# Attention's beginning reordered: weight splits between the tiles of keys and values, and values in banks of their own

**Trace summary.** The page is one execution under the profiler, slowest core; times in us unless marked ns, Lnnn a source line. Parts: engine busy times, 40 slices in busy tenths (PEclk is TensorE's granted clock), DMA queues, the critical chain, the costliest instruction groups (busy, mean ns, idle before and its releaser), DMA issues.

```text
span 682.2 us, 9044 instructions; the slowest of 8 cores (669.6 to 682.2 us)
## 1 busy us (share of the span) xinstructions
PE 635.9 (93%) x3456; PEld 479.6 (70%) x3456; DVE 358.1 (52%) x626; ACT 313.5 (46%) x607; POOL 144.8 (21%) x142
## 2 busy tenths in 40 slices
PE   4899997999999778989989989899999999999997
PEld 3787997999999566768778777899983333444432
DVE  4437266768788426493683775556540243642111
ACT  5477474666776415453553543556640212441100
POOL 0414401000000352450540720135440110100000
PEclk9999997999999899999999989999999999999887
DMA  8998473675777120202201206589989989999990
GB/s 257 336 307 263 151 218 110 197 206 194 209 196 212 35 89 1 62 1 61 63 1 61 62 1 177 182 261 316 289 298 341 311 271 299 344 343 314 343 328 24
DMA packets 36811, 131.95 MB, mean 193 GB/s; under 512 B 4128, under 2 KB 4384, under 8 KB 36768
## 3 DMA queue, kind: packets, MB, share of 16 engines
q1 hardware_dynamic: 36768, 131.37, 60.7%
HBM read 130.83 MB, written 0.52 MB: 193 GB/s over the span
## 4 chain that ended last, share of the span: by engine, by line
PE 69%; DVE 13%; ACT 7%; DMA 4%; issue 4%; SPq 2%; POOL 0%; DVEq 0%; ACTq 0%
PE bank L1619 16%; PE bank L1960 12%; PE bank L1623 8%; PE bank L1640 6%; PE bank L1642 5%; PE bank L1641 5%; PE bank L1945 4%; DMA raw_a<-in_ckv 4%; DVE low_a L1040 3%; PE bank L1949 2%; PE bank L2006 2%; DVE mx L1321 2%; ACT high_a L640 1%; ACT sq_raw L670 1%; SPq L478 1%
## 5 line engine op out<-in xcount | busy, mean ns | idle before, releaser
L1040 DVE TENSOR_TENSOR low_a<-raw_a,high_a 128x1024 fp32r<-128x1024 f32 x104 | 134.1, 1306 | 70.8 <-ACT high_a L640 70.4
L640 ACT ACTIVATE high_a<-raw_a 128x1024 fp32r<-128x1024 f32 x110 | 113.9, 1053 | 46.4 <-DMA raw_a<-in_wo 22.2
L1619 PE MATMUL bank<-xq,high_a 128*128 128x384 f32 x320 | 97.7, 371 | 0.8 <-DVE low_a L1040 0.8
L1623 PE MATMUL bank<-xq,low_a 128*128 128x192 f32 x320 | 78.3, 255 | 0.0
L1619 PE MATMUL bank<-qn,high_a 128*128 128x384 f32 x256 | 74.2, 361 | 0.0
L1623 PE MATMUL bank<-qn,low_a 128*128 128x192 f32 x256 | 62.1, 252 | 1.0 <-DVE qn L1040 1.0
L1619 PEld LDWEIGHTS bank<-xq,high_a 128*128 128x128 f32 x320 | 61.4, 192 | 1.5 <-DVE low_a L1040 1.0
L1623 PEld LDWEIGHTS bank<-xq,low_a 128*128 128x128 f32 x320 | 62.1, 195 | 0.0
L1640 PE MATMUL bank<-high_a,c_hi 128*128 128x512 f32 x128 | 52.6, 411 | 3.5 <-DVE kr_l L1040 2.2
L1642 PE MATMUL bank<-high_a,c_lo 128*128 128x512 f32 x128 | 51.1, 399 | 0.0
L1641 PE MATMUL bank<-low_a,c_hi 128*128 128x512 f32 x128 | 51.0, 399 | 0.0
(11 more groups left out here) (269 smaller groups left out, 1220.6 us busy)
## 6 DMA issues: line engine op xcount, KB each, us to landing
raw_c<-in_bin SPq DMA_DIRECT2D x34, 512.0 KB, 8.6
raw_a<-in_gate SPq DMA_DIRECT2D x32, 512.0 KB, 4.4
raw_a<-in_wo SPq DMA_DIRECT2D x32, 512.0 KB, 6.0
raw_b<-in_bin SPq DMA_DIRECT2D x30, 512.0 KB, 9.2
raw_c<-in_wob SPq DMA_DIRECT2D x20, 512.0 KB, 11.2
raw_a<-in_qup SPq DMA_DIRECT2D x12, 512.0 KB, 4.3
raw_b<-in_wob SPq DMA_DIRECT2D x12, 512.0 KB, 17.6
raw_a<-in_ckv SPq DMA_DIRECT2D x10, 512.0 KB, 11.2
```

Source lines behind the costliest of these rows:

```text
L640: return nc.scalar.activation(dst, src, ACT.Copy)
L1040: return nc.vector.tensor_tensor(dst, src, high.bitcast(F32), ALU.subtract)
L1619: return nc.tensor.matmul(dst[:, 0:2 * WIN].rearrange("p (a w) -> p a w", a=2), w_hi[:, cols], both, start=first, stop=last)
L1623: return nc.tensor.matmul(dst[:, 0:WIN], w_lo[:, cols], highs, start=False, stop=False)
```

**Old kernel.**

| | us |
|---|---|
| median of the runs | 678.58 |
| the runs | 677.87, 678.58, 701.12 |
| profiled execution, its own time | 683.95 |
| its span (first to last instruction of the slowest core, core 1) | 682.2 |
| spans of cores 0 to 7 | 680.0, 682.2, 673.1, 676.5, 675.0, 669.6, 672.3, 678.8 |

**Reference program.**

```python
def mla_mixer(h, cos, sin, w_in, g_qa, w_q_up, g_kva, w_kv_up, g_qn, g_kn, w_o):
    ...
    q = (rms_norm(c_q, g_qa) @ w_q_up).reshape(B, S, MLA_HEADS, MLA_QK)
    kv = (rms_norm(c_kv, g_kva) @ w_kv_up).reshape(B, S, MLA_HEADS, MLA_NOPE + MLA_V)
    k_nope, v = jnp.split(kv, [MLA_NOPE], axis=-1)
    ...
    q = rms_norm(q, g_qn)
    k = rms_norm(k, g_kn)
    ...
    o = dense_causal_attention(q, k, v).reshape(B, S, MLA_WIDTH)
    return (o * jax.nn.silu(gate)) @ w_o
```

**Modification.** Four things are done at attention's beginning. The values of group 0 go to banks 2 to 5, one for each tile. The second half of the gate moves: its scaling behind `qsum`, its tanh between the second and third tile of `keys(0)` on ScalarE, its product behind DVE's third sum; each head then waits only for the half of the gate that it needs. The transposes of `qsum` move from ahead of the second to ahead of the third tile, and `kr_mean`, which occupied bank 7, is read at gate chunk 13. Head 0's transposes move from behind `values(0)` to behind its third tile.

In the heads' loop the split per head is left out. The units of the next group (or, at the end, of the output projection) are split in `keys` and `values`: on ScalarE behind tiles 0 and 2, on DVE behind the sums of tiles 0 and 2 or the copies of tiles 1 and 3. Heads 14 and 15 keep a split each.

```diff
-        def value_bank(t):
-            return bank[7 * (1 - t % 2)]
+        def value_bank(g, t):
+            return bank[2 + t] if g == 0 else bank[7 * (1 - t % 2)]
...
-        def end_head(h):
-
-            return unit("kup", 0) + 6 + h
+        def end_keys(g, t):
+
+            return unit("vup", 2 * g) + t // 2 + 1
+
+        def end_values(g, t):
+
+            return unit("vup", 2 * g) + 2 + t // 2 + 1
...
             head_pair_rotated(PAIRS_A - 1)
-            gate_tanh(1)
 
             def keys(g):
 
                 for t in range(TT):
+                    if g == 0 and t == 2:
+                        gate_tanh(1)
                     tile_ready(act, "kup", s_k, g, t)
                     copy(k_tok[:, t, :], key_bank(g, t)[:, :])
                     if g or t:
                         act.wait_ge(s_kss, TT * g + t)
                     square(k_sq[:, :], key_bank(g, t)[:, :]).then_inc(s_kc, 1)
+                    if g and t % 2 == 0:
+                        splits(end_keys(g, t))
...
                     tile_ready(act, "vup", s_v, g, t)
-                    copy(v_tok[:, t, :], value_bank(t)[:, :]).then_inc(s_va, 1)
-
-            splits(end_head(-1) - 1)
+                    copy(v_tok[:, t, :], value_bank(g, t)[:, :]).then_inc(s_va, 1)
+                    splits(end_values(g, t))
+
+            splits(unit("vup", 0) + 2)
             act.wait_ge(s_cl, KL)
             act.wait_ge(s_ql, A_HEADS)
             keys(0)
-            splits(end_head(-1))
             values(0)
-            act.wait_ge(s_rqn, 1)
             keys_high(0)
...
             keys_high(1)
+            act.wait_ge(s_rqn, 1)
             for h in range(A_HEADS):
...
-                splits(end_head(h))
+                if h >= A_HEADS - 2:
+                    splits(unit("wo", 2) + h - A_HEADS + 3)
...
+                if j == 13:
+                    dve.wait_ge(s_krsum, 1)
+                    nc.vector.tensor_scalar(kr_mean[:, :], bank[7][:, 0:TT], 1.0 / QK, EPS, ALU.mult, ALU.add)
...
-            gate_scaled(1)
             rotate(PAIRS_A - 1)
...
-            gate_silu(1)
 
             def keys(g):
...
+                    if g == 0 and t == 2:
+                        gate_silu(1)
+                    if g and t % 2 == 0:
+                        splits(end_keys(g, t))
...
                 for t in range(1, TT, 2):
+                    if g == 0 and t == 3:
+                        keys_low(0)
                     tile_ready(dve, "vup", s_v, g, t)
-                    nc.vector.tensor_copy(v_tok[:, t, :], value_bank(t)[:, :]).then_inc(s_vd, 1)
...
+                    nc.vector.tensor_copy(v_tok[:, t, :], value_bank(g, t)[:, :]).then_inc(s_vd, 1)
+                    splits(end_values(g, t - 1))
...
-            splits(end_head(-1) - 1)
+            gate_scaled(1)
+            splits(unit("vup", 0) + 2)
...
             keys(0)
-            splits(end_head(-1))
             values(0)
-            keys_low(0)
-            dve.wait_ge(s_rqn, 1)
...
-                dve.wait_ge(s_gate, 2)
+                dve.wait_ge(s_gate, 1 + h // (KD // 2))
...
-                splits(end_head(h))
+                if h >= A_HEADS - 2:
+                    splits(unit("wo", 2) + h - A_HEADS + 3)
...
-                    elif t == 1:
+                    elif t == 2 and g == 0:
+                        pe.wait_ge(s_kc, 1)
                         pe.wait_ge(s_qsc, 1)
...
             def values(g):
                 def free(t):
-                    if t < 2:
-                        pe.wait_ge(s_kc, TT * g + TT - (1 - t if g else 0))
-                        if t == 1 and g:
+                    if g == 0:
+                        if t == 0:
+                            pe.wait_ge(s_pd, N_WO)
+                        elif t == 2:
+                            pe.wait_ge(s_rot, PAIRS_A)
+                    elif t < 2:
+                        pe.wait_ge(s_kc, TT * g + TT - (1 - t))
+                        if t == 1:
                             pe.wait_ge(s_kd, A_GRP * g + 3)
...
-                tokens_group("vup", s_v, g, free, value_bank)
+
+                def after(t):
+                    if g == 0 and t == 2:
+                        key_transposes(0)
+                tokens_group("vup", s_v, g, free, lambda t: value_bank(g, t), after)
...
             keys(0)
             values(0)
-            key_transposes(0)
             pe.wait_ge(s_ql, A_HEADS)
```

More of the change, by code:

```diff
@@ L1296, in values @@
                 for t in range(1, TT, 2):
+                    if g == 0 and t == 3:
+                        keys_low(0)
                     tile_ready(dve, "vup", s_v, g, t)
-                    nc.vector.tensor_copy(v_tok[:, t, :], value_bank(t)[:, :]).then_inc(s_vd, 1)
-            dve.wait_ge(s_krsum, 1)
-            nc.vector.tensor_scalar(kr_mean[:, :], bank[7][:, 0:TT], 1.0 / QK, EPS, ALU.mult, ALU.add)
+                    nc.vector.tensor_copy(v_tok[:, t, :], value_bank(g, t)[:, :]).then_inc(s_vd, 1)
+                    splits(end_values(g, t - 1))
             dve.wait_ge(s_qs, Q_CHUNKS)
@@ L1350, in _ @@
             keys_low(1)
+            dve.wait_ge(s_rqn, 1)
             for h in range(A_HEADS):
@@ L1770, in _, with tokens_group @@
                 query_sums(i)
-            def tokens_group(name, signal, g, free, dst):
+            def tokens_group(name, signal, g, free, dst, after=lambda t: None):
                 rs = [unit(name, 2 * g + i) for i in range(2)]
@@ L1785, in tokens_group @@
                         mm.then_inc(signal, 1)
+                    after(t)
             def keys(g):
@@ L1817, in key_transposes @@
                     pe.wait_ge(s_kd, h)
-                if h == 0 or h % A_GRP == 3:
+                if h % A_GRP == 3:
                     pe.wait_ge(s_vd, 2 * (h // A_GRP) + 2)
```

**Outcome.** Faster: a run takes 3.3% less time than it did.

The changed kernel ran in 656.49, 657.74, 659.05 and 731.43 us, median 658.39; the kernel before, beside it, in 677.87, 678.58, 684.45 and 701.12, median 681.52. The ratio is **0.967** (95% interval 0.958 to 0.976). The ratios here leave out executions in which one die was held at a lower clock, such as 731.43 and 701.12. Predicted were 657.6 us, in a range from 651 to 667, reckoned from the 678.58 of the first three runs before.

What follows compares the result with a forecast made beforehand. TensorE, busy for 93% of the span, was taken as the bound, leaving its stops and slow matmuls to win. 10.4 + 2.5 + 1.6 + 5.7 + 0.8 = 21.0 us took the median 678.58 to 657.6, range 651 to 667.

Steps and rivals of the forecast that it cites:

- A: Attention's beginning, first keys to first scores: 25.0 us against 35.40, so 10.4 us gained; bounds 7 and 10.8.
- B: First scores to the second tile of the next keys: 2.5 us gained; bounds 0 and 3.5.
- C: Eight slow matmuls after the stop in the next keys return to full clock: 1.6 us gained; bounds 0 and 1.6.
- D: Heads 2 to 13, two stops repeated three times: 1.9 us gained a group, 5.7 in all; bounds 0 and 8.6.
- Rival 1: Only the beginning gains, POOL's scaling sets the steady groups' stops: 15.3 us gained, 663.3 us; chance 0.18.
- E: The tail, the stop before head 15's scores goes: 0.8 us gained; bounds 0 and 1.2.
- Rival 2: Key factors come late inside values: 3 us late gives 663.8 us, 6 late gains 9.3, giving 669.3; chance 0.14.
- Rival 3: The weight stream (DMA) sets the kernel's end, so the end would stay: 678 us; chance 0.04.
- Rival 4: Slower, as the clock falls in a denser attention: at a granted 0.81, 45 us longer, 703 us; chance 0.04.

Runs made afterwards that it cites:

- e8: Changed kernel with POOL computing the power for the first group's key factors twice; first keys to tables' transposes 196.06 us against 194.25, ratio 0.969 to kernel before.
- e1: Changed kernel with splits back in the heads' loop, one per head (new beginning alone); first keys to tables' transposes 205.19 us, ratio 0.984 to kernel before.
- e7: Changed kernel with the gate's second half ahead of keys again, on ScalarE and DVE; first keys to tables' transposes 195.27 us, ratio 0.969 to kernel before.
- e12: Changed kernel with the transposes of `qsum` ahead of the second tile again; first keys to tables' transposes 194.29 us, ratio 0.966 to kernel before.
- e4: Changed kernel with ScalarE signalling each high part separately, so DVE starts `k_lo` sooner; first keys to tables' transposes 193.59 us, ratio 0.965 to kernel before.
- e5: Kernel with `k_lo` started sooner, plus the gated product ahead of the reciprocals; first keys to tables' transposes 188.46 us, ratio 0.962 to kernel before.
- e2: Kernel before with only the splits moved between tiles of keys and values; first keys to tables' transposes 205.65 us against 216.85, ratio 0.986.
- e3: Kernel before plus 34 unread matmuls ahead of four waits at attention's beginning; first keys to tables' transposes 213.90 us against 216.85, ratio 0.994.
- e9: The changed kernel itself, run again for direct comparison; first keys to tables' transposes 194.25 us, ratio 0.966 to kernel before.
- e6: Changed kernel with head 0's transposes behind the fourth tile of values again; first keys to tables' transposes 196.43 us, ratio 0.975 to kernel before.

**Why the prediction was right, and where its steps were not.**

- **A, 10.4 against 10.77.** The 3.67, 1.27, 0.88 and 2.65 are gone, as said; that the values' own banks took the 1.27 and the 0.88 is read from this, as no run changes the banks alone. The margin at head 0's transposes, 0.2 us by the prediction, was no margin (e8). But its terms were wrong twice, in opposite directions. The 3.89 for the power had a DVE split beside it; with none it takes 2.90. And a `kr_s` priced at 1.05 took 2.03, beside the split at 240.13. The second is the collision that the prediction allowed up to 0.7 for; it measured 0.98. In both cases POOL's instruction started 0.1 us behind a split (at 239.06 and 240.13) and took 0.98 or 0.99 longer than alone. The Trainium skill (SBUF — State Buffer, Who interferes with whom) says that the later of two such instructions waits out the other, and both rows agree; the loss of 1.2 by that rule did not come, for POOL had won as much at the power. e1 shows it the other way round: it has the new beginning, but the split stands beside the power, and there the power takes 3.89 again and `kr_s` 1.05 (rows below). That `qsum` was helped by two moves, each enough or nearly so, the prediction did not part (e7, e12).
- **B and C, 2.5 and 1.6 against 2.44 and 1.61.** B came out by errors that cancel. The 2.25 stop went to 0.68, not to 1.0; a stop of 0.61 for `kr_s` (at 264.34 before), which the prediction does not name, went too; and one of 0.74 before head 1's scores is new. The stops together are 1.44 shorter, not 1.25, and the other 1.0 are slow matmuls, priced at 1.2.
- **D, 1.9 a group against 1.62 (half of 3.25).** The first stop fell from 0.78 to 0.53, the second from 2.07 to 0.62. What is late next was not named for these groups: DVE waits for `kr_h` before it begins `k_lo` (e4), and its low half of the gated result lies beside POOL's scaling (e5). Rival 1 falls with e1 and e2.
- **E and the third group: the step that missed.** 1.9 + 0.8 were forecast, 4.53 came. In the kernel before the matmuls from 397.67 to 400.65 stepped by 0.43 behind the third 2.07 stop, where the prediction priced the stops alone: 1.6 us of the stretch, which is what 22.60 stands above 21.0; the other differences cancel (A 0.37 and this part 0.23 more, the two groups 0.55 less). On core 1 there were none behind the same stops of the first two groups; on core 6 it was the first group's stop that had them; and on cores 0 and 5 neither these nor those of C were there.
- **What the clock gave.** With the prediction's 2.3 us in A (2.24 in e3), 1.0 in B, and 1.6 in C and 1.6 here, about 6.5 of core 1's 22.6 us are matmuls back at full pace, and some 16 are stops. TensorE's busy time in the stretch agrees roughly: 193.31 us before, 186.37 after, 6.9 less.
- **Rivals 2, 3 and 4.** No stop for the key factors shows in the changed kernel; the end moved along, so the weight stream did not set it; and attention ran at a clock of 1.00. The median of 658.39, so near 657.6, is partly luck: core 1's stretch won 1.6 more than forecast, and what stands behind it differs by 7.4 us between the two profiles, as it does between executions of the changed kernel (238.0 here, 246.1 in e9). Rival 2's second sum, 9.3, is a slip: it takes 6 off A for 6 us late, where the first takes 3.4 for 3; by the same count it is 8.9. Nothing hangs on it.

DVE and POOL in e1 (core 2):

```profile
235.72 1.23 DVE L1041 TENSOR_TENSOR low_a<-raw_a,high_a 128x1024 fp32r<-128x1024 f32 x1
235.81 3.89 POOL L529 TENSOR_TENSOR rk<-k_mean,minus_half 128x16 f32<-128x16 f32 x1 [2.13 <-DVE k_mean L1290]
...
240.79 1.05 POOL L597 TENSOR_TENSOR kr_s<-kr_tok,rk 128x512 f32<-128x512 f32 x1
```

**What to carry to other kernels.**

Price a stop with the slow matmuls behind it: look at the step from one matmul to the next after each stop, in every repeat of a loop. When work is moved off a critical engine, ask what it then runs beside: here subtractions on DVE and POOL's work delayed each other by 1 to 2 us, and low halves made 0.6 us sooner lengthened a steady group until the order kept the two apart. Read an edit of a few us by the stretch it touches, not by the kernel's time, when the kernel's end runs at a clock that differs from execution to execution.

**What the runs showed of the hardware that was not expected.**

**Stops of one size are not always followed by slow matmuls.** On the cores shown, steps of 0.43 us came behind 3.67, 2.65, 2.25 and the third 2.07 in the kernel before, behind 3.67 and 2.65 in e2, behind 2.20 and the third 2.07 in e1, and in e3 behind 2.21 and the first 2.07 and not the later two; none came behind 2.59 in e6 and 2.10 in e8. In one execution of one program the cores differ too: e6's stretch is 196.3 to 196.4 us on five cores and 197.6 on three. Over all eight cores of the fourteen profiles, in this stretch: all 16 stops of about 3.7 us (for `qsum`, before and in e2) were followed by slow matmuls, 45 of the 128 stops of 2.05 to 2.65 us were, and none of the stops of 0.5 to 1.3 us was. What decides among those in the middle was not found.

**The lower clock at the kernel's end comes in pairs of cores.** In e9 cores 2 and 3 took 661.3 and 662.3 us, cores 0 and 1 of the same die 650.1 and 653.3. From 600 to 640 us cores 2 and 3 were granted 0.86 and the other six 1.00, at the same work. In the kernel before it was cores 0 and 1 (0.84 from 625 to 655, the other six 1.00), in e5 cores 6 and 7 (0.83 from 600 to 640). The Trainium skill (TensorE: Matmul & The Clock Gate, Seeing it yourself) has a current limit that takes a whole die to 13/16; the level agrees with the lowest rows, 0.81. The whole die does not agree in these executions: two cores of a die kept 1.00 beside two that did not. In the changed kernel's 731.43 us all four cores of a die were lower, and again by pairs: 0.83 for cores 0 and 1, 0.89 for cores 2 and 3, as means over the span.
